# Attention with keys shared between heads: the last two key tiles' exponentials enter the key-sum product directly instead of through the running sum on VectorE

## The chip, the cores and the metric

One core of one Trainium2 chip runs the whole kernel as one program. The metric is the device time of one execution in microseconds (us). The kernel before was run three times for its time, and once more under the hardware profiler.

## The reference, cut to what matters

The model is a two-layer backbone over 1024 latent tokens and 256 context tokens, all in float32. Each layer projects its tokens, runs 16 attention heads, merges them through one output projection, and then runs a mixture of 32 experts. Context queries read the 256 context keys; latent queries read all 1280 keys. The attention itself is:

```python
def one_block(qblk):
    s = jnp.einsum('bqhgd,bkhd->bhgqk', qblk, k, preferred_element_type=jnp.float32) * scale
    p = jax.nn.softmax(s, axis=-1)
    return jnp.einsum('bhgqk,bkhd->bqhgd', p.astype(v.dtype), v)
```

Eight heads (multi-head latent attention) have keys of their own. The other eight (grouped-query attention) share two key heads, four query heads to each: `q_gqa = gq.reshape(B, L, GQA_KV_HEADS, GQA_GROUP, HEAD_DIM)`. The second group is what the change touches. The part of the softmax that matters here is its denominator: for each query, the sum over all 1280 keys of the exponentials.

## The kernel before, in words

**Stages.** `backbone` calls, for each of the two layers, `projections`, `attention`, `mix_and_route`, `routing` and `experts`, with `combine` at the end. Each stage ends in a barrier of all engines, so a stage starts when the slowest engine of the one before is done. Only loads that were put ahead on purpose cross that line. The change lies in `attention` alone, which runs twice.

**Units and steps.** `attention` cuts its work into units `U`. A unit is (pair of heads, first token tile, number of token tiles, number of key tiles). A latent unit has 4 token tiles (512 queries), two heads and `NT` = 10 key tiles of 128 keys. In layer 0 there is also, for each pair, a context unit of 2 token tiles (256 queries) and `CT` = 2 key tiles, ahead of the pair's two latent units. Pairs 0 to 3 have their own keys, pairs 4 to 7 (`pair >= G0`, `G0` = 4) share keys. A step k of a unit handles one key tile.

**What a step does.** All engines run through the same double loop over units u and steps k, each with its own instructions, and meet at semaphores:

- PE, `scores(u, k)` (L1291): the transposed scores of key tile k, 128 keys by 512 queries for two heads, into one of the two halves of `st`.
- PE, `begin(v, s)` (L1256) and DVE, `maximum(v, s)` (L1415): in steps 0 to 5, 8 and 9, one sweep of 1280 scores each for a *later* latent unit (function `ahead`), whose row maximum is subtracted before the exponential. All sweeps use one PSUM area, `sc`, so `begin` waits until the `maximum` before it is done. In layer 0, steps 2 and 5 can have one more such pair for a context unit, of 256 columns.
- ACT, `exponential(u, k)` (L1361): `pt` slot j mod 8 <- exp(`st`). j counts steps over all units.
- DVE, `accumulate(u, k)` (L1429), for k = 1 to 9: `acc` = `acc` + `pt` slot, 128 x 1024 elements. After step 9, `acc` holds for each partition the sum of ten tiles; what is left is a sum over the 128 partitions.
- PE, `values(u, k)` (L1305): the product of the values with the exponentials, accumulated in PSUM tile `op` over the ten key tiles, in two column tiles of 64 (one head each). They are held back and issued in bunches: tiles 0 and 1 in step 2, tiles 2 to 4 in step 5, tiles 5 to 7 in step 8, and tiles 8 and 9 in step 0 of the *next* unit.
- ACT, `take_values` (L1368): copies `op` out, in step 0 of the next unit.
- PE, `sums(u)` (L1319): in step 1 of the next unit, behind that step's `scores` and `begin`. It multiplies a matrix of ones with `acc`, which sums over the partitions. The 1024 columns are split in four matmuls of 256 columns, each with a stationary operand of 32 columns and with a result on its own 32 partitions of `op` (four column tiles). The last unit of a layer uses two matmuls of 512 columns with 64 stationary columns instead (L1316).
- ACT, `take_sums` (L1374) copies the sums out. Then POOL sends them through DRAM into a narrow shape (L1474, L1477), DVE inverts them (L1435), POOL brings the inverse back (L1479, L1484) and scales the result (L1488). The last unit has this on DVE directly: a reciprocal from PSUM (L1453) and a product (L1458).

Every f32 matmul of this kernel stands in the trace as two instructions, so `sums` shows as 8 instructions, and one `values` as 4.

**Waits.** `sums` waits for `acc_done` (all additions of its unit) and for `op_taken`. `exponential` may write a `pt` slot again, 8 steps later, when `values` and `accumulate` have read it. `accumulate(u, 1)` waits until `sums(u - 2)` is done, since `acc` has two halves.

The order on each engine is the order in which these loops are written. On PE a step is, in short:

```python
scores(u, k); turn(v); begin(v, s)
if k == 0 and u > 0: values(u - 1, 8), values(u - 1, 9)
if k == 1 and u > 0: sums(u - 1)
values(u, i) for i in held(u, k); begin(context)
```

and on DVE: `maximum` of the later unit, `accumulate(u, k)`, `maximum` of a context unit, and `invert`.

Of the kernel before, what the change touches and what calls it, by code (L numbers as in the profile page):

```python
# [19 lines left out]
P = 128  # L20
# [7 lines left out]
NT = CT + LT  # L28
# [4 lines left out]
H_MLA, QLORA, KVLORA, NOPE, ROPE, VD = 8, 384, 256, 64, 32, 64  # L33
# [972 lines left out]
def attention(nc, A, S, C, kept, layer):  # L1006
# [15 lines left out]
    G0 = H_MLA // 2  # L1022
    first_layer = layer < DEPTH - 1
    U = []
# [6 lines left out]
    AT = [sum(unit[3] for unit in U[:u]) for u in range(len(U) + 1)]  # L1031
    PT, QR, RC = 8, 5, 32
    QB = P // 4
# [60 lines left out]
    def held(u, k):  # L1094
# [2 lines left out]
            return range(0)  # L1097
        return {2: range(0, 2), 5: range(2, 5), 8: range(5, 8)}.get(k, range(0))

    PRO = A_NO[LATENT[1], 1] + 1  # L1100

    with ExitStack() as cx:
# [13 lines left out]
        pt = sb("pt", [P, PT, 2, 512])  # L1116
        acc = sb("acc", [P, 2, 2, 512])
# [10 lines left out]
        op = cx.enter_context(nc.psum_tensor(f"at_op{layer}", [P, 512], F32))  # L1128
# [12 lines left out]

        def sums_done(u):

            return sum(unit[3] - 1 for unit in U[:u + 1])

        def q_there(u, x):

# [83 lines left out]
        def _(pe):  # L1231
# [76 lines left out]

            def sums(u):

                nq = U[u][2] * P
                pe.wait_ge(acc_done, sums_done(u))
                pe.wait_ge(op_taken, u + 1)
                if u == len(U) - 1:
                    for h in range(2):
                        ins = nc.tensor.matmul(op[VD * h:VD * h + VD, 0:nq], C["ones"][:, 0:VD], acc[:, u % 2, h, 0:nq], start=True, stop=True)  # L1316
                else:
                    for part in range(4):
                        ins = nc.tensor.matmul(op[QB * part:QB * part + QB, 0:nq // 2], C["ones"][:, 0:QB],  # L1319
                                               acc[:, u % 2, part // 2, (part % 2) * nq // 2:(part % 2 + 1) * nq // 2], start=True, stop=True)  # L1320
                ins.then_inc(r_full, 1)

            for v in early:
# [28 lines left out]
        def _(act):  # L1352
            def exponential(u, k):
                nq = U[u][2] * P
                j = AT[u] + k
                act.wait_ge(s_full, j + 1)
                if j >= PT:
                    act.wait_ge(v_done, j - PT + 1)
                    w = max(i for i in range(len(U)) if AT[i] <= j - PT)
                    act.wait_ge(acc_done, sums_done(w - 1) + max(j - PT - AT[w], 1))  # L1360
                nc.scalar.activation(pt[:, j % PT, :, 0:nq], st[:, j % 2, :, 0:nq], ACT.Exp).then_inc(exp_done, 1)  # L1361

            def take_values(u):
# [46 lines left out]
        @block.vector  # L1410
        def _(dve):
            def maximum(v, s):
                kb = U[v][3]
                dve.wait_ge(a_full, A_NO[v, s] + 1)
                nc.vector.tensor_reduce(nm[:, v % 3, s:s + 1], score_bank(A_NO[v, s])[:, 0:kb * P], AX.X, ALU.max, negate=True).then_inc(max_done, 1)  # L1415

            def accumulate(u, k):
                nq = U[u][2] * P
                j = AT[u] + k
                out = acc[:, u % 2, :, 0:nq]  # L1420
                dve.wait_ge(exp_done, j + 1)
                if k == 1:
                    if u >= 2:
                        dve.wait_ge(r_full, u - 1)
                    before = pt[:, (j - 1) % PT, :, 0:nq]
                else:
                    dve.wait_ge(acc_done, sums_done(u - 1) + k - 1)
                    before = out
                nc.vector.tensor_tensor(out, before, pt[:, j % PT, :, 0:nq], ALU.add).then_inc(acc_done, 1)  # L1429

            def invert(u):

                dve.wait_ge(dc_loaded, 16 * (u + 1))
                n = 2 * U[u][2] * P // RC
                nc.vector.reciprocal(rc[0:n, u % 2, :], dc[0:n, u % 2, :]).then_inc(inv_done, 1)  # L1435

            for v, s in begun[:PRO]:
                maximum(v, s)
            for u in range(len(U)):
                for k in range(U[u][3]):  # L1440
                    for v, s in ahead(u, k):
                        maximum(v, s)
                    if k > 0:
                        accumulate(u, k)
                    for v, s in context_ahead(u, k):
                        maximum(v, s)
                    for w in inverted(u, k):
                        invert(w)
            u = len(U) - 1
            nq = U[u][2] * P  # L1450
            dve.wait_ge(r_full, u + 1)
            dve.wait_ge(ot_ready, u - 1)
            nc.vector.reciprocal(rinv[:, u % 2, 0:nq], op[:, 0:nq]).then_inc(inv_done, 1)  # L1453
            dve.wait_ge(inv_done, u + 1)
            dve.wait_ge(op_taken, u + 1)
            dve.wait_ge(o_stored[u % 2], 16 * (u // 2))
            dve.wait_ge(ot_ready, u)
            nc.vector.tensor_tensor(ot[:, u % 2, 0:U[u][2], :].rearrange("p a n -> p (a n)"), raw[:, u % 2, 0:nq],  # L1458
                                    rinv[:, u % 2, 0:nq], ALU.mult).then_inc(ot_ready, 1)
# [1206 lines left out]
```

## Time and profile before

| | us |
|---|---|
| median of 3 runs | 3516.88 |
| lowest and highest | 3510.06, 3520.23 |
| the profiled execution's own time | 3521.96 |
| its span, first to last instruction | 3520.2 |
| `attention` of layer 0, about | 421 to 952 |
| `attention` of layer 1, about | 2120 to 2627 |

How to read it: the profile gives for each engine (PE is TensorE's matmuls, PEld its weight loads, DVE is VectorE, ACT is ScalarE, POOL is GpSimd, SP is SyncE) the time in which it was busy. A busy engine need not be the one that sets the end, so the views of waits and the timeline have to be read beside it. In the timeline a line is one or several instructions of the same kind: its start, the time until the last of them ended, and in brackets how long the engine had been idle before, with what ended the idle time. Ends of matmuls are modelled.

### The profile page before, as it was taken

What the parts mean: (1) busy time and instruction counts of PE and PEld (TensorE: products, weight loads), DVE (VectorE), ACT (ScalarE), POOL (GpSimd) and SP (SyncE); (2) the same over time, 40 slices, a digit from 0 to 9 for tenths busy, and PEclk for the clock granted to TensorE, in tenths of its full rate; (3) what the DMA queues carried; (4) which work ended last, traced back from release to release, by engine and by line L of the source; (5) the groups of instructions that cost most, each with busy time, mean ns of one, the idle gap of its engine ahead of it and who ended that gap; (6) DMA issues with size and microseconds to landing.
All of it is one profiled execution on the core that took longest, in us unless ns stands there. A gap on an engine that the chain in (4) does not pass through costs nothing. (4 is left out here: it accounts for less than half of the span.)

```text
span 3520.2 us, 44966 instructions
## 1 busy us (share of the span) xinstructions
PE 3189.6 (91%) x14916; PEld 2288.8 (65%) x14916; DVE 2626.4 (75%) x2481; ACT 1776.4 (50%) x2050; POOL 1409.4 (40%) x1065
## 2 busy tenths in 40 slices
PE   6999599999896999999969986999989699999995
PEld 3677355544485788888857774555438488888882
DVE  2344466777687899999968865777868699999995
ACT  2333233334410788888854442333341288888883
POOL 2121011111211777777742210111111288888882
PEclk8999699999998999999989997999999799999997
DMA  7665722132264889879953536312115579899865
GB/s 270 248 244 190 200 62 70 43 86 57 84 232 161 297 331 377 317 254 385 387 216 125 189 130 170 90 47 70 40 66 210 207 271 376 305 372 359 321 257 211
DMA packets 284777, 732.63 MB, mean 208 GB/s; under 512 B 63896, under 2 KB 173136, under 8 KB 233320
## 3 DMA queue, kind: packets, MB, share of 16 engines
q0 software_dynamic: 109840, 502.86, 38.3%
q1 hardware_dynamic: 157368, 175.09, 16.2%
q10 hardware_dynamic: 17440, 53.10, 4.1%
q8 instruction: 63, 1.03, 0.1%
q14 instruction: 66, 0.54, 0.1%
HBM read 723.65 MB, written 122.40 MB: 240 GB/s over the span
## 5 line engine op out<-in xcount | busy, mean ns | idle before, releaser
L2327 DVE TENSOR_TENSOR ex_wl<-ex_back,ex_wh 128x2048 fp32r<-128x2048 f32 x288 | 652.2, 2291 | 95.0 <-ACT ex_wh L2241 94.9
L1361 ACT ACTIVATE at_pt<-at_st 128x1024 f32<-128x1024 f32 (+1 forms) x336 | 336.6, 1004 | 568.0 <-PE at_st L1291 566.9
L2241 ACT ACTIVATE ex_wh<-ex_back 128x2048 fp32r<-128x2048 f32 x288 | 551.3, 1920 | 30.5 <-PE ex_vp L2172 17.1
L1415 DVE TENSOR_REDUCE at_nm<-at_sc 128x1 f32<-128x1280 f32 (+1 forms) x276 | 378.3, 1371 | 210.7 <-PE at_sc L1256 208.1
L1429 DVE TENSOR_TENSOR at_acc<-at_acc,at_pt 128x1024 f32<-128x1024 f32 x256 | 322.3, 1259 | 94.5 <-ACT at_pt L1361 92.3
L2327 DVE TENSOR_TENSOR ex_wl<-ex_front,ex_wh 128x2048 fp32r<-128x2048 f32 x144 | 324.0, 2290 | 11.9 <-ACT ex_wh L2241 11.9
L2073 POOL DMA_INDIRECT ex_back<-in_w_down,piece_of x144 | 310.2, 2154 | 46.0 <-issue 43.7
L1305 PE MATMUL at_op<-at_pt,at_va 128*64 128x512 f32 (+1 forms) x1344 | 318.7, 603 | 0.2
L2241 ACT ACTIVATE ex_wh<-ex_front 128x2048 fp32r<-128x2048 f32 x144 | 275.2, 1922 | 84.9 <-SPq L2113 60.7
L1291 PE MATMUL at_st<-at_q,at_km 96*128 96x512 f32 (+3 forms) x1008 | 268.7, 407 | 16.4 <-DMA at_q<-at_nmT 14.4
L1291 PEld LDWEIGHTS at_st<-at_q,at_km 96*128 96x128 f32 (+1 forms) x1008 | 182.6, 195 | 98.1 <-issue 52.9
L2190 PE MATMUL ex_yp<-ex_wh,ex_hh 128*128 128x512 f32 x576 | 233.5, 405 | 1.8 <-ACT ex_hh L2245 1.8
L2170 PE MATMUL ex_vp<-ex_wh,ex_xh 128*128 128x512 f32 x576 | 231.7, 402 | 0.0
L2170 PE MATMUL ex_gp<-ex_wh,ex_xh 128*128 128x512 f32 x576 | 225.5, 392 | 4.9 <-DVE ex_xl L2318 4.7
L2191 PE MATMUL ex_yp<-ex_wl,ex_hh 128*128 128x512 f32 x576 | 228.1, 396 | 0.0
L2172 PE MATMUL ex_gp<-ex_wh,ex_xl 128*128 128x512 f32 x576 | 225.9, 392 | 0.0
L2172 PE MATMUL ex_vp<-ex_wh,ex_xl 128*128 128x512 f32 x576 | 225.5, 391 | 0.0
L2171 PE MATMUL ex_gp<-ex_wl,ex_xh 128*128 128x512 f32 x576 | 225.4, 391 | 0.0
L2171 PE MATMUL ex_vp<-ex_wl,ex_xh 128*128 128x512 f32 x576 | 224.4, 390 | 0.0
L1305 PEld LDWEIGHTS at_op<-at_pt,at_va 128*64 128x64 f32 x1344 | 85.9, 139 | 151.6 <-issue 133.7
L2195 PE MATMUL ex_yp<-ex_wh,ex_hl 128*128 128x512 f32 x576 | 180.8, 396 | 0.0
L880 PE MATMUL zp<-w_in,hP 128*128 128x480 f32 x360 | 159.5, 586 | 8.7 <-ACT hP L478 5.5
(302 smaller groups left out, 6749.3 us busy)
## 6 DMA issues: line engine op xcount, KB each, us to landing
ad_w<-in_w_ada POOLq DMA_DIRECT2D x48, 1024.0 KB
at_q<-q_g SPq DMA_DIRECT2D x48, 256.0 KB, 4.5
k_n<-T SPq DMA_DIRECT2D x20, 512.0 KB, 3.8
q_n<-T SPq DMA_DIRECT2D x20, 512.0 KB, 5.3
q_g<-T SPq DMA_DIRECT2D x20, 512.0 KB, 3.9
at_km<-k_n SPq DMA_DIRECT2D x16, 640.0 KB, 10.5
mr_ot<-o_s SPq DMA_DIRECT2D x18, 512.0 KB, 5.2
h_s<-mr_h ACTq DMA_DIRECT2D x18, 512.0 KB, 2.7
```

The lines of the kernel that those rows point to most:

```text
L1291: ins = nc.tensor.matmul(st[:, j % 2, h, 0:nq], kk, qq, start=(m == 0), stop=(m == len(passes) - 1))
L1305: ins = nc.tensor.matmul(op[VD * h:VD * h + VD, 0:nq], va[:, k, col * VD:(col + 1) * VD], pt[:, j % PT, h, 0:nq], start=(k == 0), stop=(k ...
L1361: nc.scalar.activation(pt[:, j % PT, :, 0:nq], st[:, j % 2, :, 0:nq], ACT.Exp).then_inc(exp_done, 1)
L1415: nc.vector.tensor_reduce(nm[:, v % 3, s:s + 1], score_bank(A_NO[v, s])[:, 0:kb * P], AX.X, ALU.max, negate=True).then_inc(max_done, 1)
L1429: nc.vector.tensor_tensor(out, before, pt[:, j % PT, :, 0:nq], ALU.add).then_inc(acc_done, 1)
L2073: pool.indirect_dma_start(early.raw(u, p).rearrange("p a n -> p (a n)"), None, w, bass.IndirectOffsetOnAxis(R["wi"][:, p % 2, b:b + 1], 0) ...
L2170: nc.tensor.matmul(out[:, :], xh[:, k, :], wh[:, q, j, :], start=(k == 0), stop=False)
L2171: nc.tensor.matmul(out[:, :], xh[:, k, :], wl[:, q, j, :], start=False, stop=False)
L2172: ins = nc.tensor.matmul(out[:, :], xl[:, k, :], wh[:, q, j, :], start=False, stop=(k == KC - 1))
L2190: nc.tensor.matmul(out, hh[:, 2 * k + c, :], W[0][:, c, cols], start=(k == 0 and c == 0), stop=False)
L2241: nc.scalar.activation(wh[:, q], early.raw(u, p), ACT.Copy).then_inc(hi_done, 1)
L2327: nc.vector.tensor_tensor(wl[:, q], early.raw(u, p), wh[:, q].bitcast(F32), ALU.subtract).then_inc(lo_done, 1)
```

## The change

For latent units of pairs 4 to 7 (shared keys), `direct(u)` is 2: the last two key tiles are no longer added to `acc`. Their exponentials are multiplied with ones on PE, accumulated in PSUM with the product of `acc`. `sums(u)` then has three rows of four matmuls (or, in the last unit, of two) where it had one. `accumulate` runs for k = 1 to 7. A `pt` slot of tiles 8 and 9 is free when `sums` of its unit is done.

```diff
+    def direct(u):
+
+        return 2 if U[u][0] >= G0 and U[u][3] == NT else 0
...
         def sums_done(u):
 
-            return sum(unit[3] - 1 for unit in U[:u + 1])
+            return sum(U[w][3] - 1 - direct(w) for w in range(u + 1))
...
             def sums(u):
 
-                nq = U[u][2] * P
+                nq, kb = U[u][2] * P, U[u][3]
                 pe.wait_ge(acc_done, sums_done(u))
                 pe.wait_ge(op_taken, u + 1)
-                if u == len(U) - 1:
-                    for h in range(2):
-                        ins = nc.tensor.matmul(op[VD * h:VD * h + VD, 0:nq], C["ones"][:, 0:VD], acc[:, u % 2, h, 0:nq], start=True, stop=True)
-                else:
-                    for part in range(4):
-                        ins = nc.tensor.matmul(op[QB * part:QB * part + QB, 0:nq // 2], C["ones"][:, 0:QB],
-                                               acc[:, u % 2, part // 2, (part % 2) * nq // 2:(part % 2 + 1) * nq // 2], start=True, stop=True)
+                rows = [acc[:, u % 2]] + [pt[:, (AT[u] + k) % PT] for k in range(kb - direct(u), kb)]
+                n, w = (2, nq) if u == len(U) - 1 else (4, nq // 2)
+                for i, src in enumerate(rows):
+                    for part in range(n):
+                        h, c = 2 * part // n, part % (n // 2) * w
+                        ins = nc.tensor.matmul(op[P // n * part:P // n * (part + 1), 0:w], C["ones"][:, 0:P // n], src[:, h, c:c + w],
+                                               start=(i == 0), stop=(i == len(rows) - 1))
                 ins.then_inc(r_full, 1)
...
                     act.wait_ge(v_done, j - PT + 1)
                     w = max(i for i in range(len(U)) if AT[i] <= j - PT)
-                    act.wait_ge(acc_done, sums_done(w - 1) + max(j - PT - AT[w], 1))
+                    if j - PT - AT[w] < U[w][3] - direct(w):
+                        act.wait_ge(acc_done, sums_done(w - 1) + max(j - PT - AT[w], 1))
+                    else:
+                        act.wait_ge(r_full, w + 1)
...
-                    if k > 0:
+                    if 0 < k < U[u][3] - direct(u):
                         accumulate(u, k)
```

## Rows read from the trace of the kernel before

**Rows 1.** The page, busy time of each engine.
```profile
PE 3189.6 (91%) x14916; PEld 2288.8 (65%) x14916; DVE 2626.4 (75%) x2481; ACT 1776.4 (50%) x2050; POOL 1409.4 (40%) x1065
```
**Rows 2.** Stretches of layer 1: length, busy PE, PEld, DVE, ACT, POOL, PE clock, DMA, GB/s.
```profile
2398.90:2623.40 224.50, 208.86 (x887) 105.91 (x885) 171.45 (x137) 91.04 (x105) 31.71 (x48) 0.99 0.18 53
2405.02:2433.20 28.18, 26.34 (x114) 13.77 (x113) 23.17 (x18) 11.26 (x14) 3.91 (x6) 1.00 0.23 66
2421.04:2433.77 12.73, 12.36 (x56) 6.31 (x56) 10.51 (x8) 5.70 (x7) 2.31 (x3) 1.00 0.40 104
2409.32:2416.00 6.68, 5.26 (x23) 3.59 (x22) 5.82 (x5) 3.08 (x3) 0.00 (x0) 1.00 0.01 1
```
**Rows 3.** PE's waits in the shared-key units, layer 0, then layer 1: total, times, longest.
```profile
PE at_sc L1256 <- DVE at_nm L1415: 10.8, 16, 1.1
...
PE at_sc L1256 <- DVE at_nm L1415: 12.6, 21, 0.8
...
PE at_op L1316 <- ACT at_raw L1368: 0.8, 1, 0.8
```
**Rows 4.** Timeline, layer 1, from step 8 of a shared-key unit to step 2 of the next.
```profile
2422.75 2.79 PE L1305 MATMUL at_op<-at_pt,at_va 128*64 128x512 f32 x12
...
2424.89 2.28 DVE L1429 TENSOR_TENSOR at_acc<-at_acc,at_pt 128x1024 f32<-128x1024 f32 x1
...
2426.51 0.75 PE L1256 MATMUL at_sc<-at_kg,at_q 128*128 128x512 f32 x3
...
2427.30 1.49 DVE L1415 TENSOR_REDUCE at_nm<-at_sc 128x1 f32<-128x1280 f32 x1
...
2428.71 1.22 DVE L1429 TENSOR_TENSOR at_acc<-at_acc,at_pt 128x1024 f32<-128x1024 f32 x1
2428.85 0.85 PE L1256 MATMUL at_sc<-at_kg,at_q 128*128 128x512 f32 x3 [0.34 <-DVE at_nm L1415]
...
2429.62 1.94 PE L1305 MATMUL at_op<-at_pt,at_va 128*64 128x512 f32 x8
...
2433.20 0.64 PE L1319 MATMUL at_op<-at_acc,c_ones 128*32 128x256 f32 x8
2433.31 1.49 DVE L1415 TENSOR_REDUCE at_nm<-at_sc 128x1 f32<-128x1280 f32 x1 [1.99 <-PE at_sc L1256]
2433.77 0.50 PE L1291 MATMUL at_st<-at_q,at_kg 128*128 128x512 f32 x1
```
**Rows 5.** Timeline, layer 1, steps 3 to 5 of a shared-key unit.
```profile
2411.14 1.49 DVE L1415 TENSOR_REDUCE at_nm<-at_sc 128x1 f32<-128x1280 f32 x1 [0.86 <-PE at_sc L1256]
...
2412.69 0.85 PE L1256 MATMUL at_sc<-at_kg,at_q 128*128 128x512 f32 x3 [0.66 <-DVE at_nm L1415]
...
2415.22 0.84 PE L1256 MATMUL at_sc<-at_kg,at_q 128*128 128x512 f32 x3 [0.75 <-DVE at_nm L1415]
```
**Rows 6.** All additions and key-sum matmuls of layer 1's shared-key stretch: ns min/median/max.
```profile
L1429 DVE TENSOR_TENSOR at_acc<-at_acc,at_pt x65: 1212/1217/2287, 2400.5 to 2620.3; 128x1024 f32<-128x1024 f32 x65
...
L1319 PE MATMUL at_op<-at_acc,c_ones x64: 379/391/403, 2405.0 to 2602.4; 128*32 128x256 f32 x64
```
**Rows 7.** Timeline, layer 0: the key sums of a context unit, and what follows on PE.
```profile
715.57 0.43 PE L1319 MATMUL at_op<-at_acc,c_ones 128*32 128x128 f32 x8
...
715.92 0.50 PE L1291 MATMUL at_st<-at_q,at_kg 128*128 128x512 f32 x1
```
**Rows 8.** Timeline, layer 0, end of the attention stage: the last unit's sums.
```profile
944.77 1.22 DVE L1429 TENSOR_TENSOR at_acc<-at_acc,at_pt 128x1024 f32<-128x1024 f32 x1 [2.29 <-ACT at_pt L1361]
945.92 0.60 ACT L1368 ACTIVATE at_raw<-at_op 128x512 f32<-128x512 f32 x1 [1.18 <-PE at_op L1305]
946.66 1.08 PE L1316 MATMUL at_op<-at_acc,c_ones 128*64 128x512 f32 x4 [0.79 <-ACT at_raw L1368]
947.77 3.36 DVE L1453 RECIPROCAL at_rinv<-at_op 128x512 f32<-128x512 f32 x1 [1.78 <-PE at_op L1316]
```
**Rows 9.** Timeline, layer 1, POOL: the store of the inverted sums.
```profile
2419.37 0.50 POOL L1479 DMA_DIRECT2D inv_s<-at_rc  x1 [10.56 <-DVE at_rc L1435]
```
**Rows 10.** DVE's waits in layer 0's shared-key stretch, the row of the inversion.
```profile
DVE at_rc L1435 <- DMA at_dc<-den_s: 1.4, 2, 1.2
```

## The prediction

> **What bounds the kernel now.** I read the page first, then the table of stretches, then the two engines' waits, and last the timeline of the steps that the change touches.
>
> The page shows PE busy 91% and DVE 75% of the span [rows 1]. That is a mean over stages, so it only says that a move of work from DVE to PE needs a reason in its own stage. The shared-key stretch of layer 1 lasts 224.5 us; PE is busy 208.9 of it (93%), DVE 171.5 (76%), and PE's granted clock is 0.99, its higher level [rows 2]. One latent unit takes 28.18 us from one `sums` to the next, with 26.34 us of PE and 23.17 of DVE. Both are close enough to the length that the place decides, not the mean.
>
> Two stretches of a unit differ. In steps 3 to 5 (2409.32 to 2416.00) DVE is busy 5.82 of 6.68 us and PE 5.26. From step 8 to the next unit's step 1 (2421.04 to 2433.77) PE is busy 12.36 of 12.73 us and DVE 10.51 [rows 2]. The waits agree: PE waits for a maximum of DVE 10.8 us in layer 0's shared-key units and 12.6 us in layer 1's [rows 3], 23.4 us in all, and the timeline puts most of it on the `begin`s of steps 4 and 5, 0.66 and 0.75 us [rows 5]. The reason is a round trip: a sweep on PE fills the only score area, DVE reduces it, and only then may PE start the next. What the change removes (the additions of tiles 8 and 9) is not in these steps.
>
> **The change part by part.** It touches the latent units of four pairs, two per pair and layer: 16 units. Two of them are last units of a layer, 14 are not.
>
> *Additions removed.* Each unit loses two DVE additions of 1.22 us (median; up to 2.29) [rows 6], so DVE is relieved of at least 32 x 1.22 = 39 us. What is that worth? See who waits behind them [rows 4]. The addition of tile 8 runs from 2424.89 to 2427.17. The sweep of step 9 starts at 2426.51, takes 0.75, and so ends at 2427.26. Its maximum starts at 2427.30, so the sweep held it, not the addition, though by only 0.1 us, and this is the longest kind of that addition. The addition of tile 9 starts at 2428.71, behind that maximum; the next sweep starts at 2428.85, when the maximum is done. While DVE adds, PE makes this sweep and then 1.94 us of `values`. Afterwards DVE stands idle for 1.99 us in front of the maximum of step 1. So both additions lie beside work of PE, and DVE has time to spare behind them. I cost their removal at 0. The bounds: nothing given back, and at most all of the 23.4 us that PE waits for DVE in these units.
>
> *Matmuls added.* `sums` gets two more rows of four column tiles with 256 columns each. One row costs what its columns cost, if the four tiles run beside each other as now. The trace has `sums` in two widths: 0.64 us with 256 columns [rows 4] and 0.43 us with 128 [rows 7], so 128 columns are 0.21 us and a row of 256 is 0.43; the fixed remainder of 0.2 is paid once. From start of `sums` to start of the next scores it is 0.57 us (2433.20 to 2433.77) [rows 4] against 0.35 (715.57 to 715.92) [rows 7], and gives 0.44. A second route: `values`, accumulating in PSUM as the new rows will, takes 2.79 us for three key tiles and 1.94 for two [rows 4], 0.85 to 0.86 for one. One of them is two column tiles of 512 columns, twice a row. I take 0.86 us for the two rows. All of it is on the path: PE runs without a wait from the sweep of step 0 on, and the next scores and the sweep of step 2, for which DVE will wait, stand behind `sums`. 14 x 0.86 = 12.0 us. Bounds: 0, if some wait behind it shrinks by as much; and 3.4 us per unit if the four tiles ran one behind another (four times 0.86).
>
> *Can the waits of steps 4 and 5 take it up?* Only if PE's lateness were caught up by DVE. But DVE waited 0.86 us for the sweep of step 3 already [rows 5], and 1.99 us for that of step 1. A later PE makes both longer, and the round trip of steps 4 and 5 starts from that sweep and is as long as before. Nothing is hidden.
>
> *Last units.* Their `sums` is two matmuls of 512 columns and starts at 946.66, when ACT's copy is done (945.92 + 0.60); the last addition was done at 945.99, so its removal gives nothing. DVE's reciprocal waits for `sums`, and the end of the stage for that [rows 8]. Two more rows are as long as two `values`, 2 x 0.86 = 1.7 us, in each layer: 3.4 us. Bounds: 0 and twice that (the two tiles in turn).
>
> *Waits moved.* An exponential that reuses the slot of tile 8 or 9 now waits for `sums`. In a latent unit it is that of step 6 or 7, in a latent unit behind a context unit that of step 4 or 5; `sums` was issued in step 1 of the following unit, at least three steps before. Cost 0; were it late, ACT would stand, and with it the scores on PE. The sum of a unit reaches ACT, POOL and the DRAM trip 0.86 us later. In layer 1 POOL waits 10.56 us for the inversion that DVE makes in step 5 [rows 9], so there is slack. In layer 0, behind context units, DVE does wait for that trip, 1.4 us in two places [rows 10]; there PE and the trip are late by the same 0.86 us, which is counted already. No DMA is added or moved.
>
> *Sum.* 12.0 + 3.4 - 0 = 15.4 us. Attention ends in a barrier, so the later stages move with it. The profiled execution took 3521.96 us (span 3520.2 and 1.8 around it), 5.1 above the median; against it the sum gives 3537.4. Against the median of 3516.88 it gives 3532.3, my forecast: +0.44%. A measurement of this kernel can tell about 0.3% (10.6 us) from no change, so this is just beyond that.
>
> **The rivals.**
>
> *A: DVE sets the pace, and the relief counts.* For it: 23.4 us of PE waits on DVE, and additions of up to 2.29 us right in front of a maximum. Place: the maxima of steps 9 and 0. It decides if the addition of tile 8 ends later than the sweep of step 9. In the row it ends 0.1 us earlier, so little speaks for it; PE's wait behind it in step 0 is 0.34 us [rows 4], which is a round trip again. Price at its best: 15.4 - 23.4 = -8.0 us, 3508.9, faster, though inside 0.3%; with luck in the timing somewhat more. Chance 0.05.
>
> *B: part of it is hidden.* If half of the new rows' time went into PE's waits of steps 4 and 5 (they sum to 1.41 us a unit, more than 0.86), 12.0 would become 6.0 and the time 3526.3; all of it, 3520.3. For it is only the size of those waits; the idle DVE in front of steps 1 and 3 speaks against it. Chance 0.14.
>
> *C: the column tiles do not overlap once they accumulate.* 14 x 3.4 + 2 x 3.4 = 54 us, 3571. Against it: `values` accumulates in two column tiles at 0.86 us. Chance 0.04.
>
> *D: the issue of many short matmuls is the limit.* The rows speak against it: 8 instructions of 128 columns take 0.35 us from the first to the next scores [rows 7], 44 ns each, while a row of 256 columns has 53 ns for each. If each of the 16 new instructions cost the 71 ns of the present `sums` (0.57 / 8) [rows 4], they would take 1.14 us, the sum would be 14 x 1.14 + 3.4 = 19.4 us and the time 3536.3. Chance 0.05. The Trainium skill, page TensorE: Matmul & The Clock Gate, section "Wait — 56ns, not 53.3ns?", states that the sequencer's ucode spends about 62 ns on a matmul, which is the bound when the array's work is shorter; by it the estimate would be 14 x 16 x 0.062 = 13.9 us in place of the 12.0, and 3534 in all. The 44 ns of the trace disagree with that rule here.
>
> **How the numbers follow.** The full cost, as summed, has 0.72; A 0.05, B 0.14, C 0.04, D 0.05. The range is from 3523 to 3541, the forecast with 9 us on either side: it takes in B with half of it hidden, D, and the scatter of a median (the three runs lie 10 us apart). Slower by over 0.3% means over 3527.4: most of the full cost's chance (0.64), C and D, in all 0.73. Within 0.3%: the rest of the full cost, B and most of A, 0.23. Faster by over 0.3%: 0.04.
>
> **What would show each step.** In the changed profile: `sums` of a shared-key unit as 24 instructions taking about 1.5 us (0.64 + 0.86); the last units' 12 taking about 2.8; 32 additions fewer; a unit of about 29.0 us instead of 28.18; PE's wait for DVE's maxima still near 23 us; DVE's waits for sweeps and exponentials longer by the time of its missing additions; the attention stages 7 to 8 us longer each. I am wrong if a unit stays at 28.2 us or falls (A or B), if `sums` takes over 3 us (C) or about 1.8 (D), or if an exponential shows a wait for `sums`.

## The result, and the profile after

| | before | changed |
|---|---|---|
| median, us | 3515.28 (4 runs) | 3534.1 (4 runs) |
| lowest and highest, us | 3510.06, 3520.23 | 3530.66, 3535.0 |
| the profiled execution, its span, us | 3521.96, 3520.2 | 3530.66, 3528.8 |

The ratio of the changed kernel to the one before is 1.0037, with a 95% interval from 1.0023 to 1.0052. That is 13 us slower, from 8 to 18. Seven executions in a later session gave 1.0036 (1.0023 to 1.0049). The medians of single sessions differ by more, 18.8 us in the table and 15.3 us in the later session: executions of the kernel before lie up to 16 us apart, so the total by itself is not known better than that interval. The prediction was 15.4 us slower, 3532.3 us.

The page's line of busy times, to be held against [rows 1]:

```profile
PE 3196.9 (91%) x15156; PEld 2297.4 (65%) x15156; DVE 2585.2 (73%) x2449; ACT 1776.8 (50%) x2050; POOL 1405.5 (40%) x1065
```

DVE has 32 instructions fewer and 41 us less work. PE has 240 matmul instructions more. Their busy time rose by only 7 us. Instructions of different column tiles run beside each other and count once: in the unit below PE has 0.69 us more than in [rows 2] (27.03 after 26.34), and with the last units' rows that makes some 13 us. So PE's other work took some 6 us less in this execution. The busy times alone show neither the size nor the sign of the change.

The table of stretches does, read over exactly one latent unit of layer 1, from one `sums` to the next (columns as in [rows 2]):

```profile
2434.57:2463.47 28.90, 27.03 (x131) 14.38 (x130) 20.02 (x16) 11.26 (x14) 3.90 (x6) 1.00 0.24 64
2463.47:2492.37 28.90, 27.03 (x131) 14.38 (x130) 20.02 (x16) 11.27 (x14) 3.92 (x6) 1.00 0.23 66
```

A unit takes 28.90 us where it took 28.18 [rows 2], although DVE works 3.15 us less in it. The next view is the timeline of the changed kernel from step 9 of a shared-key unit to step 2 of the next, the place of [rows 4], and below it steps 4 and 5, the place of [rows 5]:

```profile
2428.66 1.49 DVE L1422 TENSOR_REDUCE at_nm<-at_sc 128x1 f32<-128x1280 f32 x1 [2.33 <-PE at_sc L1260]
...
2430.21 0.85 PE L1260 MATMUL at_sc<-at_kg,at_q 128*128 128x512 f32 x3 [0.35 <-DVE at_nm L1422]
...
2434.57 0.64 PE L1323 MATMUL at_op<-at_acc,c_ones 128*32 128x256 f32 x8
2434.68 1.49 DVE L1422 TENSOR_REDUCE at_nm<-at_sc 128x1 f32<-128x1280 f32 x1 [2.09 <-PE at_sc L1260]
2435.03 1.05 PE L1323 MATMUL at_op<-at_pt,c_ones 128*32 128x256 f32 x16
2436.00 0.50 PE L1295 MATMUL at_st<-at_q,at_kg 128*128 128x512 f32 x1
...
2437.04 0.75 PE L1260 MATMUL at_sc<-at_kg,at_q 128*128 128x512 f32 x3
...
2437.72 1.94 PE L1309 MATMUL at_op<-at_pt,at_va 128*64 128x512 f32 x8
2437.82 1.49 DVE L1422 TENSOR_REDUCE at_nm<-at_sc 128x1 f32<-128x1280 f32 x1 [0.52 <-PE at_sc L1260]
...
2442.96 0.85 PE L1260 MATMUL at_sc<-at_kg,at_q 128*128 128x512 f32 x3 [0.66 <-DVE at_nm L1422]
...
2445.49 0.85 PE L1260 MATMUL at_sc<-at_kg,at_q 128*128 128x512 f32 x3 [0.76 <-DVE at_nm L1422]
```

Three things are to be seen. First, the addition of tile 8 is gone, and DVE stands idle for 2.33 us in its place, until the sweep of step 9 is there; PE's wait in step 0 is 0.35 us, where it was 0.34 before. Second, from the start of `sums` to the next scores it is 1.43 us (2434.57 to 2436.00) where it was 0.57 [rows 4]: 0.86 us more, the size that was forecast. Third, PE's waits of steps 4 and 5 are 0.66 and 0.76 us, as in [rows 5].

The waits say the same for the whole stretch. PE's waits for DVE's maxima, layer 0 and layer 1 (against [rows 3]), and then DVE's waits for sweeps in layer 1:

```profile
PE at_sc L1260 <- DVE at_nm L1422: 10.4, 16, 0.8
...
PE at_sc L1260 <- DVE at_nm L1422: 11.7, 18, 0.8
...
DVE at_nm L1422 <- PE at_sc L1260: 48.0, 33, 3.8
```

PE waited 22.1 us for DVE, after 23.4. DVE waited 48.0 us for sweeps of layer 1, after 23.5. DVE's busy time in this stretch fell from 171.5 to 148.6 us, by 22.9. The time that was taken off DVE has turned into waiting of DVE.

The end of layer 0's attention, against [rows 8]:

```profile
946.07 1.08 PE L1323 MATMUL at_op<-at_acc,c_ones 128*64 128x512 f32 x4 [0.79 <-ACT at_raw L1375]
946.95 1.92 PE L1323 MATMUL at_op<-at_pt,c_ones 128*64 128x512 f32 x8
948.90 3.36 DVE L1460 RECIPROCAL at_rinv<-at_op 128x512 f32<-128x512 f32 x1 [8.34 <-PE at_op L1323]
```

From the first of these matmuls to the reciprocal it is 2.83 us instead of 1.11, so 1.72 more, as forecast.

**Why two profiles differ by 8.6 us and not by 13.** A mark that is in every unit is the start of ACT's copy of the values (`take_values`). From mark to mark, two own-key units of layer 0, which the change does not touch, took 36.06 and 36.22 us in the changed kernel's profile and 37.89 and 39.24 in that of before: 4.9 us that do not come from the change (in the other profiles of this study they take from 34 to 38 us). Single shared-key units were disturbed too, in both profiles: one of layer 1 took 31.53 us in the changed kernel, and in the kernel before one of layer 1 took 29.81 and one of layer 0 took 29.51. The last section comes back to these. From here on the length of single units is compared, not the span. Summed over the units by these marks, the change costs, with the three disturbed units counted like their neighbours: in layer 1, 6 units x 0.71, then 0.87 in the last unit (it holds the sums of the one before it), then 1.72 for its own sums; in layer 0, 3 context units x 0.85 and 3 second latent units x 0.59 (0.56 and 0.62 in the two that were undisturbed in both profiles), then 0.85 and 1.72. Together 13.7 us, which agrees with the measured 13 us.

### The profile page after: what moved, and what is told of

It reads as the page before. It is cut to its first block and busy times, and to the rows that moved or that the text cites. A ratio compares the mean times of both kernels' runs of the same rounds, so it can differ in the third digit from the quotient of the medians.

```text
span 3528.8 us, 45382 instructions
## 1 busy us (share of the span) xinstructions
PE 3196.9 (91%) x15156; PEld 2297.4 (65%) x15156; DVE 2585.2 (73%) x2449; ACT 1776.8 (50%) x2050; POOL 1405.5 (40%) x1065
## 5 line engine op out<-in xcount | busy, mean ns | idle before, releaser
L1436 DVE TENSOR_TENSOR at_acc<-at_acc,at_pt 128x1024 f32<-128x1024 f32 x224 | 277.3, 1238 | 86.1 <-ACT at_pt L1368 83.9
L1309 PEld LDWEIGHTS at_op<-at_pt,at_va 128*64 128x64 f32 x1344 | 85.0, 138 | 148.6 <-issue 133.6
```

Of the source, the lines that this page charges most:

```text
L1309: ins = nc.tensor.matmul(op[VD * h:VD * h + VD, 0:nq], va[:, k, col * VD:(col + 1) * VD], pt[:, j % PT, h, 0:nq], start=(k == 0), stop=(k ...
```

## The experiments

Theory 1 is the prediction's with one size corrected by the profile: PE sets the pace, the rows cost 0.71 us a unit in layer 1 and the relief of DVE is worth nothing. Rival A is that DVE's relief counts. In rival A2 it is worth the missing 0.14 us.

### The changed kernel again

> The changed kernel as it is, timed in more rounds, as the measure for the others. Theory 1 (each shared-key unit of layer 1 grows by 0.71 us, from 28.19 to 28.90, as its profile shows, and each last unit by 1.7): 14 x 0.71 + 3.4 = 13.3 us over the kernel before, a ratio of about 1.0038. Rival B (part of it is hidden in layer 0, where the marks of the first profile grew by less): 7 to 10 us, ratio 1.002 to 1.003.

Ratio 1.0036 (1.0023 to 1.0049), a median of 3533.9 us over 7 executions beside 3518.7 for the kernel before. It fits theory 1's 1.0038, but the interval does not shut out rival B's 1.002 to 1.003. The units of its profile do: between the same marks as above, the undisturbed ones of layer 1 take 28.91 to 28.93 us, the second latent units of layer 0 take 28.59 to 28.62, and the context units 5.02 us as in the first profile, so in layer 0 no more is hidden than in the first profile.

### The relief alone

```diff
-        return 2 if U[u][0] >= G0 and U[u][3] == NT else 0
+        return 2 if U[u][0] >= G0 and U[u][3] == NT and u != len(U) - 1 else 0
...
-                rows = [acc[:, u % 2]] + [pt[:, (AT[u] + k) % PT] for k in range(kb - direct(u), kb)]
+                rows = [acc[:, u % 2]]
...
-                nc.scalar.activation(den[:, u % 2, 0:n], op[:, 0:n], ACT.Copy).then_inc(den_taken, 1)
+                nc.scalar.activation(den[:, u % 2, 0:n], op[:, 0:n], ACT.Copy, bias=0.001).then_inc(den_taken, 1)
```

> Only the relief of VectorE: in the shared-key units (but for the last unit of a layer) the additions of key tiles 8 and 9 are left out, and no rows on TensorE take their place, so the softmax's denominator lacks these two tiles; a constant of 0.001 is added where ScalarE copies the sums out, at no cost, so that none is zero. TensorE does just what it did in the kernel before. Since other tokens then go to other experts, the later stages may take another time; the attention stages and the length of a unit are what counts. Theory 1 (the additions lie beside TensorE's work): a unit of layer 1 stays at 28.19 us within 0.05, VectorE is only idle for longer; total within 3 us of before. Rival A (VectorE sets part of the pace): a unit gets shorter by 0.5 us or more, 7 us or more in all. Rival A2 (the relief is worth 0.14 us a unit, which is why the change cost 0.72 and not 0.86): 28.05 us a unit.

Three marks of layer 1 (the timeline of ACT), one unit apart each:

```profile
2466.90 0.60 ACT L1375 ACTIVATE at_raw<-at_op 128x512 f32<-128x512 f32 x1 [2.08 <-PE at_op L1309]
...
2495.13 0.60 ACT L1375 ACTIVATE at_raw<-at_op 128x512 f32<-128x512 f32 x1 [2.08 <-PE at_op L1309]
...
2523.36 0.60 ACT L1375 ACTIVATE at_raw<-at_op 128x512 f32<-128x512 f32 x1 [2.04 <-PE at_op L1309]
```

28.23 us a unit, after 28.19 to 28.20 in the kernel before. Two additions less per unit, 3.2 us of DVE's work (19.9 us after 23.1 between two such marks), gave nothing. PE's waits in steps 4, 5 and 0, in the timeline of the same kernel, are what they were:

```profile
2447.97 0.85 PE L1260 MATMUL at_sc<-at_kg,at_q 128*128 128x512 f32 x3 [0.66 <-DVE at_nm L1422]
...
2450.50 0.85 PE L1260 MATMUL at_sc<-at_kg,at_q 128*128 128x512 f32 x3 [0.75 <-DVE at_nm L1422]
...
2464.12 0.86 PE L1260 MATMUL at_sc<-at_kg,at_q 128*128 128x512 f32 x3 [0.36 <-DVE at_nm L1422]
```

Rivals A and A2 are out for these units. The total was 1.0050 (1.0030 to 1.0069) of before, and that says nothing of the relief: from the last mark of layer 0's attention to the first of layer 1's it is 1278.7 us instead of 1240.7. That is where the stage of the experts lies; this kernel leaves two tiles out of the denominator, so other tokens go to other experts, which was expected to change that time and was not looked into.

### The load alone

```diff
-                    if 0 < k < U[u][3] - direct(u):
+                    if k > 0:
...
-                rows = [acc[:, u % 2]] + [pt[:, (AT[u] + k) % PT] for k in range(kb - direct(u), kb)]
+                rows = [pt[:, (AT[u] + k) % PT] for k in range(kb - direct(u), kb)] + [acc[:, u % 2]]
...
-                                               start=(i == 0), stop=(i == len(rows) - 1))
+                                               start=(i in (0, direct(u))), stop=(i in (direct(u) - 1, len(rows) - 1)))
```

> Only the load on TensorE: all additions stay on VectorE, and the rows of key tiles 8 and 9 are multiplied as well, into the same place, ahead of the running sum's row that overwrites them. Theory 1: a unit of layer 1 takes 28.90 us, as in the changed kernel, since the 0.14 us that are missing from 0.86 come from TensorE's wait in step 2 for the maximum of step 1, which had been there before; total as the changed kernel within 2 us. Rival A2 (the missing 0.14 us come from the additions that were removed): 29.05 us a unit, 2 us more than the changed kernel. Rival A (relief is worth more): more than that, 7 us or more.

```profile
2493.09 0.60 ACT L1375 ACTIVATE at_raw<-at_op 128x512 f32<-128x512 f32 x1 [2.10 <-PE at_op L1309]
...
2522.02 0.60 ACT L1375 ACTIVATE at_raw<-at_op 128x512 f32<-128x512 f32 x1 [2.04 <-PE at_op L1309]
...
2550.95 0.60 ACT L1375 ACTIVATE at_raw<-at_op 128x512 f32<-128x512 f32 x1 [2.06 <-PE at_op L1309]
```

The marks again, of the kernel with the load alone. 28.93 us a unit, 0.03 more than in the changed kernel's first profile, no more than in its second (28.91 to 28.93), and not 0.15. (Two units before these took 30.54 and 30.56 us; a row on that stands in the last section.) The total is 1.0034 (1.0023 to 1.0045) of before, the same as the changed kernel's. So the rows on PE are all of the loss, and the 0.14 us that are missing from 0.86 are not a gain from fewer additions. In layer 0 the second latent units took 28.59 to 28.63 us. The changed kernel had 28.55 to 28.57 in its first profile and 28.59 to 28.62 in its second, so there too no gain from the removed additions can be seen.

Where the 0.14 are is seen in the timeline of the kernel before, in the sweep of step 2:

```profile
2434.86 0.53 PEld L1256 LDWEIGHTS at_sc<-at_kg,at_q 128*128 128x128 f32 x3 [0.31 <-DVE at_nm L1415]
2434.86 0.85 PE L1256 MATMUL at_sc<-at_kg,at_q 128*128 128x512 f32 x3
```

The maximum of step 1 runs from 2433.31 to 2434.80 [rows 4]. This sweep starts right behind it and takes 0.85 us, a length that `begin` has where it waited; in the changed kernel it takes 0.75. So PE had a wait there that the bracket of its matmuls did not show, because the modelled ends of the matmuls before it covered it. The line of its weight loads (PEld) does show it: idle before, released by the maximum. In the changed kernel that line has no bracket. The added rows use the wait up, and the starts on PE show that they do it here and nowhere else. Laid over each other from `sums` on, the unit of the changed kernel is 0.86 us later up to the last matmul of step 2's scores. Behind the sweep it is 0.71 us later, and it stays so, within 0.05 us, until the next `sums`. From the start of that last score matmul to the start of the `values` behind the sweep it is 1.05 us before (2434.59 to 2435.64) and 0.91 in the changed kernel (2436.81 to 2437.72).

In layer 0 there is a second such place, in step 3, where the sweep waits for the maximum of a context unit. The lines of its weight loads, before and changed:

```profile
749.94 0.53 PEld L1256 LDWEIGHTS at_sc<-at_kg,at_q 128*128 128x128 f32 x3 [0.47 <-DVE at_nm L1415]
...
746.70 0.53 PEld L1260 LDWEIGHTS at_sc<-at_kg,at_q 128*128 128x128 f32 x3 [0.36 <-DVE at_nm L1422]
```

The wait is 0.47 us before and 0.36 in the changed kernel: here 0.11 us more are taken up, behind the 0.14 of step 2.

### The load twice

```diff
-                rows = [acc[:, u % 2]] + [pt[:, (AT[u] + k) % PT] for k in range(kb - direct(u), kb)]
+                rows = [pt[:, (AT[u] + k) % PT] for k in range(kb - direct(u), kb)] + [acc[:, u % 2]] + [pt[:, (AT[u] + k) % PT] for k in range(kb - direct(u), kb)]
...
-                                               start=(i == 0), stop=(i == len(rows) - 1))
+                                               start=(i in (0, direct(u))), stop=(i in (direct(u) - 1, len(rows) - 1)))
```

> The changed kernel with its two added rows multiplied twice (once to be overwritten), so the load on TensorE doubles and the relief of VectorE stays. Theory 1: no slack is left in step 2, so the second pair of rows costs its full 0.86 us: a unit of layer 1 takes 29.76 us, and the sum is 14 x 0.86 + 3.4 = 15.4 us over the changed kernel. Rival B (TensorE's waits for VectorE take rows up): less than 0.7 us a unit. Rival D (the issue of short matmuls is the limit): over 1.1 us a unit, 19 us or more.

```profile
2502.32 0.60 ACT L1375 ACTIVATE at_raw<-at_op 128x512 f32<-128x512 f32 x1 [1.59 <-PE at_op L1309]
...
2532.11 0.60 ACT L1375 ACTIVATE at_raw<-at_op 128x512 f32<-128x512 f32 x1 [2.02 <-PE at_op L1309]
...
2561.91 0.60 ACT L1375 ACTIVATE at_raw<-at_op 128x512 f32<-128x512 f32 x1 [2.06 <-PE at_op L1309]
```

By these marks a unit takes 29.79 us, 0.89 more than with the rows once. The total is 1.0076 (1.0057 to 1.0096) of before, and between the medians of this and the changed kernel lie 13.3 us (3547.3 against 3533.9), 2 less than expected. In the unit, the second pair of rows pays its full price, while the first had 0.14 us of slack. In layer 0 the second latent units rose by 0.9 us as well, to 29.47.

### Relief where DVE is busiest

```diff
-        return 2 if U[u][0] >= G0 and U[u][3] == NT else 0
+        return (3, 4) if U[u][0] >= G0 and U[u][3] == NT else ()
...
+    def added(u, k):
+
+        return sum(i not in direct(u) for i in range(1, k + 1))
...
-                    if 0 < k < U[u][3] - direct(u):
+                    if k > 0 and k not in direct(u):
```

(The other uses of `direct`, in `sums_done`, `sums`, `exponential` and `accumulate`, follow from it. One of them adds a wait: the `pt` slots of tiles 3 and 4 are written again in steps 1 and 2 of the next unit, and there the exponential now waits for `sums`.)

> The change applied to other tiles: the exponentials of tiles 3 and 4 go straight into the key sums and their additions are left out, those of tiles 8 and 9 stay. The rows on TensorE are the same in number and place; the relief lies in steps 3 and 4, where VectorE is busiest (5.82 of 6.68 us in the kernel before). Theory 1 (in those steps the round trip sweep, maximum, next sweep sets the pace; an addition only holds the next maximum by about 0.2 us, and only that of tile 3 is in front of a maximum for which TensorE then waits): 28.7 to 28.9 us a unit of layer 1, total within 3 us of the changed kernel. Rival A (VectorE is the limit in those steps, only the change took its additions from the wrong place): two additions of 1.22 us less against 0.71 us of rows, 27 to 28 us a unit, a ratio to the kernel before of 0.994 to 0.999.

28.81 us a unit (for example from 2491.24 to 2520.05), total 1.0039 (1.0026 to 1.0052). Even in steps 3 and 4 two additions less are worth only 0.1 us in layer 1. PE still waits, and now DVE waits for the sweep in front of the same maximum:

```profile
2443.59 0.85 PE L1264 MATMUL at_sc<-at_kg,at_q 128*128 128x512 f32 x3 [0.66 <-DVE at_nm L1426]
...
2444.47 1.49 DVE L1426 TENSOR_REDUCE at_nm<-at_sc 128x1 f32<-128x1280 f32 x1 [0.94 <-PE at_sc L1264]
...
2446.02 0.85 PE L1264 MATMUL at_sc<-at_kg,at_q 128*128 128x512 f32 x3 [0.65 <-DVE at_nm L1426]
```

Each of the two waits for the other. It is the round trip through the one score area that fills these steps, not DVE's 87% of busy time.

The added wait can be seen in step 1, on ACT:

```profile
2436.85 1.03 ACT L1372 ACTIVATE at_pt<-at_st 128x1024 f32<-128x1024 f32 x1 [2.65 <-PE at_op L1327]
```

It holds DVE's first addition by 1.11 us, and the maximum of step 2 comes late. In layer 1 DVE has caught up by step 3, where it waits 0.37 us for the sweep, so the reading of steps 3 to 5 stands. In layer 0 it has not caught up by the context maximum: the second latent units took 29.10 us, 0.5 more than in the changed kernel. So the total of this kernel is no clean measure of the relief; the units of layer 1 are.

### Work put into the round trips

If PE sets the pace and its only slack is these round trips, then PE's own work belongs into them. Three of the `values` are moved (in the kernel before, and in the changed one):

```diff
+        if U[u][0] >= G0:
+            return {2: range(0, 2), 3: range(2, 3), 4: range(3, 4), 5: range(4, 5), 8: range(5, 8)}.get(k, range(0))
         return {2: range(0, 2), 5: range(2, 5), 8: range(5, 8)}.get(k, range(0))
```

> The kernel before, with the value products of tiles 2, 3 and 4 of the shared-key units issued one by one in steps 3, 4 and 5 instead of together in step 5. TensorE then has 0.86 us of work between a sweep and the next where it waited 0.66 and 0.75 us for the maximum. Theory 1 (TensorE sets the pace in these units and its only slack is these round trips): 1.41 us of waits go, two more changes of the column tiling cost about 0.14 us each, so a unit of layer 1 takes 28.2 - 1.1 = 27.1 us, 14 units give 15 us, the two last units lose 0.3 each: ratio to before about 0.996. Rival A (VectorE sets the pace in steps 3 to 5, where it is busy 5.82 of 6.68 us): at most 0.86 us of the 6.68 can go; a unit not below 27.3 us.

> The same spreading in the changed kernel. Theory 1: TensorE has no waits left that could take up its rows, so they cost the full 0.86 us: a unit of layer 1 takes 27.1 + 0.86 = 27.95 us and the total is 14 to 15.4 us over the spread kernel without the change, about as fast as the kernel before (ratio 0.999 to 1.001). Rival A (with TensorE denser, VectorE becomes the limit and the relief now counts): the difference between the two spread kernels is under 8 us.

Steps 3 and 4 of the spread kernel without the change, in PE's timeline:

```profile
2434.63 0.75 PE L1258 MATMUL at_sc<-at_kg,at_q 128*128 128x512 f32 x3
2435.31 1.08 PE L1307 MATMUL at_op<-at_pt,at_va 128*64 128x512 f32 x4
...
2437.36 0.75 PE L1258 MATMUL at_sc<-at_kg,at_q 128*128 128x512 f32 x3
2438.04 1.08 PE L1307 MATMUL at_op<-at_pt,at_va 128*64 128x512 f32 x4
```

No wait is left in these steps, and a unit takes 26.97 us (27.1 was expected). The three bunches of `values` take 1.01 us each, where the one took 2.73, so 0.15 us for each added change of tiling. From the sweep of step 3 to the scores of step 6 it is 7.16 us after 8.37, so the waits that went were 1.5 us and not the 1.41 of the brackets. The total is 0.9949 (0.9936 to 0.9962) of before, 18 us faster and 3 us more than expected, though the interval holds what was expected too. This is below the 27.3 us that rival A allowed, so DVE was not the limit.

The spread changed kernel stands at 0.9986 (0.9976 to 0.9997), with 27.70 to 27.73 us in three of the five units of layer 1 (27.87 and 28.42 in the others; in the latter PE waited 1.3 us for the DMA that brings the row maxima), so at least 0.73 over the spread kernel. Between the medians of the two lie 12.9 us. The change costs as much as before, though 14 to 15.4 had been expected: the sweep of step 2 still takes 0.85 us in the spread kernel, so a wait in front of it was left, and there the unit of the spread changed kernel goes from 0.86 to 0.71 us behind. Where PE is denser the relief of DVE still buys nothing.

### One more value product moved

```diff
-            return {2: range(0, 2), 3: range(2, 3), 4: range(3, 4), 5: range(4, 5), 8: range(5, 8)}.get(k, range(0))
+            return {2: range(0, 2), 3: range(2, 3), 4: range(3, 4), 5: range(4, 5), 8: range(5, 7), 9: range(7, 8)}.get(k, range(0))
```

> The spread kernel without the change, and besides the value product of tile 7 moved from step 8 to step 9, between the sweep of step 9 and that of the next unit's step 0, where TensorE waited 0.34 us for the maximum of step 9. Theory 1: a further 0.34 - 0.14 = 0.2 us a unit, 3 us in all over the first spread kernel, ratio to before about 0.995. Rival: the 0.14 us for the change of tiling is larger behind a sweep, and nothing or less than nothing is left.

0.9939 (0.9925 to 0.9953), a median of 3502.8 us beside 3505.7: the fastest kernel of this study, faster than the one before by about 21 us. A unit of layer 1 fell to 26.42 to 26.45 us, 0.54 us less than with the first spreading where 0.2 had been expected. The reason is again that a matmul's bracket shows only part of a wait. The sweep of step 0 in the first spread kernel:

```profile
2451.91 0.53 PEld L1258 LDWEIGHTS at_sc<-at_kg,at_q 128*128 128x128 f32 x3 [0.82 <-DVE at_nm L1417]
2451.91 0.84 PE L1258 MATMUL at_sc<-at_kg,at_q 128*128 128x512 f32 x3 [0.38 <-DVE at_nm L1417]
```

From the last score matmul before this sweep to the `values` behind it, it was 1.54 us (2451.13 to 2452.67) and is now 0.91 (2472.40 to 2473.31). So the wait was worth 0.63 us, not the 0.34 that the expectation took from a bracket. The sweep of step 9 is followed 0.06 us sooner, and the moved bunch costs 0.15: 0.63 + 0.06 - 0.15 = 0.54. The medians gained only 2.9 us, where 0.54 us a unit would give some 7. Two second latent units of layer 0 had a stretch of lower clock in this profile and took 29.3 us, after 28.9; the rest is not explained.

### Is there a place where the relief counts after all?

In layer 0 the second latent unit of a pair took 28.9 us in the spread kernel and only 28.0 in the spread changed one, against the sum. That looked like rival A. The kernel that has the rows and all additions tells it apart (the edit is that of the load alone together with the spreading).

> The spread kernel with the added rows and with all additions kept. It differs from the spread changed kernel by the relief alone. In layer 0 the second latent unit of a pair took 28.9 us in the spread kernel and 28.0 in the spread changed one, though that has 0.86 us more to do. Theory 1 (this gap is TensorE's clock, granted at the lower level for some 3 us in step 7 of the first and not of the second; the relief is worth nothing): total within 4 us of the spread changed kernel, a unit of layer 1 at 27.73 us, and in layer 0 a unit of 29.8 us where the rows show such a stretch of lower clock and of 28.0 to 28.1 where they don't. Rival A (with TensorE dense the relief counts in those units): 29.0 us or more without any stretch of lower clock, 5 us or more over the spread changed kernel.

Total 0.9998 (0.9989 to 1.0006) of before, beside 0.9986 (0.9976 to 0.9997) for the spread changed kernel. The two were timed in different sessions on different chips. Their medians, 3519.1 and 3518.6 us, lie 0.5 us apart, but the kernel before had 3520.9 in the one session and 3523.8 in the other, so by the ratios it is 0.12%, about 4 us, with intervals that overlap. The totals do not tell a relief of nothing from one of some us. The units do: in layer 1 the undisturbed ones took 27.70 to 27.72 us, where the spread changed kernel had 27.70 to 27.73, and in layer 0 the three units in question took 29.57, 28.04 and 27.98 us, where that had 28.05, 27.98 and 28.03. So the additions are worth nothing where the clock stays up, and what is left is the one unit of 29.57. The table of stretches (columns as in [rows 2]) for the first of them, up to the row maxima's turning in step 6, and behind it:

```profile
752.00:754.60 2.60, 1.59 (x6) 0.88 (x6) 1.85 (x5) 1.07 (x2) 0.47 (x1) 1.00 0.00 0
754.60:758.00 3.40, 3.15 (x9) 2.51 (x10) 1.30 (x2) 1.39 (x3) 1.07 (x3) 0.56 0.17 55
```

The same place in the spread kernel, where all three units were long:

```profile
811.70:815.70 4.00, 2.35 (x11) 0.92 (x8) 3.25 (x5) 1.38 (x3) 0.50 (x1) 1.00 0.00 0
815.70:819.10 3.40, 3.40 (x9) 2.66 (x10) 1.33 (x2) 1.29 (x2) 1.04 (x2) 0.53 0.20 67
```

And in the spread changed kernel, where none was:

```profile
814.30:818.30 4.00, 2.35 (x10) 0.91 (x7) 3.25 (x5) 1.41 (x3) 0.50 (x1) 1.00 0.00 0
818.30:820.90 2.60, 2.60 (x12) 2.02 (x12) 1.23 (x2) 1.59 (x3) 1.04 (x2) 1.00 0.07 21
```

In front of that place PE is busy only 2.35 of 4.00 us in the last two kernels alike (it waits for ACT and DVE to turn the row maxima, twice in a row). Behind it the granted clock is 0.53 in the one and 1.00 in the other, and 0.56 in the long unit of the first. The spread kernel has such a stretch in each of its three long units, the spread changed kernel has none in layer 0's shared-key units, and the third kernel has one, in its long unit. The long units are TensorE's clock at its lower level, 1.2 instead of 2.4 GHz, and not DVE.

## Why the prediction was right

**The removed additions, costed at 0: right, and shown.** Left out alone, they gave nothing in layer 1 (28.23 us a unit). Kept beside the rows, they cost no more than two profiles of one kernel differ, in either layer. Taken from the busiest steps instead, they were worth 0.1 us a unit in layer 1. The argument from [rows 4], that the sweep and not the addition held the maximum of step 9, is confirmed by the 2.33 us of idle DVE that now stand there, in front of a maximum that starts as late as before behind its sweep.

**The added rows, 0.86 us a unit: the size on PE was right, the price was 0.71 in layer 1.** `sums` takes 0.86 us longer, and 1.43 us in all for 24 instructions. The step that failed is "PE runs without a wait from the sweep of step 0 on": it had a wait for the maximum of step 1, in front of the sweep of step 2, that took up 0.14 us. The matmul's line shows no bracket there; that of the weight loads, which [rows 4] leaves out, does. In layer 0 the second latent units lost only 0.56 and 0.62 us. There a context unit's sweep and maximum stand in step 2 as well, so there is a second round trip. The starts on PE show where the time went: 0.86 us late behind `sums`, 0.72 behind the sweep of step 2, 0.62 from the sweep of step 3 on. The context units and the last units, which have no sweep behind these rows, and the second pair of rows paid 0.85 to 0.89. Instead of 12.0 us the fourteen units cost 10.3.

**The last units, 1.7 us each: right**, 1.72. **The waits moved, 0: right**; no exponential waits for `sums`. **The sum**, 15.4 us, should have been 13.7; the measured ratio gives 13, from 8 to 18. The interval would hold either sum, so it is the units that tell them apart.

**Rival B** (part of it hidden) had the right idea, but 1.7 us were hidden and not 6 or 12, and in another place than it named: the waits of steps 4 and 5 took up nothing. **Rival A** falls with the relief alone and with the relief in steps 3 and 4. **Rival C** falls, since `sums` does not take 3 us. **Rival D** falls as well: if the issue of short matmuls were the limit at 71 ns each, the second pair of rows would have cost 1.14 us a unit, and it cost 0.89, 56 ns for each of its 16 instructions. The Trainium skill, page TensorE: Matmul & The Clock Gate, section "Wait — 56ns, not 53.3ns?", has about 62 ns of ucode per matmul, but only with hardware decode off, a condition that the prediction leaves out; as an estimate, the 16 instructions would have taken 0.99 us by it. This case's rows stay below that, and no run shows which way the matmuls were decoded.

**The forecast of the profile** held for the two things that tell the theories apart: PE's waits for maxima stayed (22.1 us after 23.4), and DVE's idle time grew by what was taken from it. The forecast that each attention stage would be 7 to 8 us longer could not be seen in this pair of profiles: the last mark of layer 0 lies at 945.33 us after 945.92, because of the own-key units.

## What to carry to other kernels

Before work is moved from an engine at 76% to one at 93%, look in the timeline for what stands behind the work that is to go; if the next instruction on that engine waits for the other engine anyway, the relief is worth nothing and the load is paid almost in full. Where two engines wait for each other in turn, taking additions off the one that is busy 87% was worth 0.1 us of 28.9; putting the other's own work into the gap paid, here three value products for 18 us. Read PE's waits in the lines of its weight loads too: twice here the matmul's bracket hid a wait or part of one (0.14 us, and 0.63 for a bracket of 0.38). And compare single units between fixed marks when two profiles are held against each other: 5 us were hidden by units that the change did not touch.

## What the runs showed of the hardware

**Spells of the lower clock.** In most profiles one or more units of the attention stage are 0.9 to 1.7 us longer than their neighbours at a lower clock, in the kernel before too. The stretches around one of them in the kernel before (steps 4 and 5, and what follows):

```profile
2553.50:2556.20 2.70, 1.79 (x7) 1.17 (x7) 2.70 (x4) 1.28 (x2) 0.00 (x0) 1.00 0.03 6
2556.20:2559.60 3.40, 3.39 (x9) 1.50 (x11) 3.10 (x3) 0.33 (x1) 0.00 (x0) 0.52 0.00 0
```

The granted clock is 0.52 for 3.4 us, right behind the steps in which PE was busy 1.79 of 2.70 us, and the unit took 29.81 us instead of 28.20. The same steps in the other units, with the same waits, kept the clock at 1.00, so it does not come every time. In the kernel with the load alone it came twice in the same steps, in the units of 30.54 and 30.56 us. In the spread kernel, without those waits, the six shared-key units of layer 1 that have all their sweeps took 26.96 to 27.00 us each, and the clock was 1.00 from 2410 to 2600. In this one profile, then, the spreading spared a spell of layer 1 besides the waits; in layer 0 it had three. Whether spells have a part in the 3 us that it gained beyond what was expected is not shown.

Two units were longer still: 31.53 us in the changed kernel's profile and 31.49 in its second, 2.6 us over their neighbours. The first, in the timeline of PE:

```profile
2545.83 0.50 PE L1295 MATMUL at_st<-at_q,at_kg 128*128 128x512 f32 x1 [1.60 <-DMA at_q<-at_nmT]
...
2547.54 3.61 PE L1309 MATMUL at_op<-at_pt,at_va 128*64 128x512 f32 x8
```

In step 9 PE waited 1.60 us for the DMA that brings the row maxima, and behind it the `values` took 3.61 us instead of 1.94, at the lower clock (0.51 from 2547.5 to 2550.9). Neither the kernel with the load alone nor that with the load twice shows such a unit in its one profile, so nothing ties it to the change. Why that DMA is late in some units was not followed up.

**Column tiles that accumulate.** Four tiles of 32 columns, fed with rows of 256 f32 columns that add to the same PSUM area, take 0.43 to 0.45 us a row, whether they start a sum or continue one (0.86 us for the two rows added, 0.89 for the second pair); two tiles of 64 with 512 columns take 0.86 (1.72 for two rows in the last units). Each of these matmuls is two instructions in the trace. Those of the scores and the sweeps, whose operands the kernel declares as float32r, are one each (four and three a step).
